# Last quarter of the first feed-forward: one product moved forward in idle banks, the last one on its own, its weight remainder made by GpSimd in pieces

## What was changed

In the last quarter of the first feed-forward the order of products becomes M1, M2, M6, M5, M3, M7, M4. M3 goes to banks 0 and 1, M4 to banks 2 and 3, both started afresh. M5 is no longer under M3, and M7 no longer under M4: VectorE adds M5 into its block and M3 in a second pass, and ScalarE copies the M7 banks into the last block, to which M4 is added. `w_lo` of M4 is made by GpSimd in four pieces, the roots of tokens 0 to 255 between the second and third; TensorE waits for piece after piece, and turns the first items before the last one. ScalarE makes `w_hi` of the first projection unit after the normalization instead of before it; its `w_lo` is waited for in pieces.

The diff, without the declarations of the semaphores:

```diff
@@ -100,6 +100,7 @@
 X_BANK, Y_BANK, W_BANK = 6, 4, 2
 PRODUCTS = ((OP_M1, X_BANK, True, 0), (OP_M2, W_BANK, True, 1), (OP_M6, X_BANK, False, 2), (OP_M5, Y_BANK, True, 3),
             (OP_M7, X_BANK, False, 0), (OP_M3, Y_BANK, False, 1), (OP_M4, X_BANK, False, 2))
+PRODUCTS_LAST = PRODUCTS[:4] + ((OP_M3, 0, True, 1), (OP_M7, X_BANK, False, 0), (OP_M4, W_BANK, True, 2))
 
 
 A11, A12A, A12B, A_S2, A_S1, A_S3, A_S4, A22 = range(1, 9)
@@ -380,6 +382,18 @@
 
             return 48 * (g - g // QUARTERS)
 
+        def halves_made(g):
+
+            return HALVES_Q * g - g // QUARTERS
+
+        def place_of(g, op):
+
+            return {OP_M3: OP_M7, OP_M7: OP_M3}.get(op, op) if g == QUARTERS - 1 else op
+
+        def op_bank(g, op):
+
+            return {o: b for o, b, _, _ in (PRODUCTS_LAST if g == QUARTERS - 1 else PRODUCTS)}[op]
+
         def op_source(u0, n):
 
             even, odd = raw[:, u0 % 2], raw[:, (u0 + 1) % 2]
@@ -388,7 +402,7 @@
         def reads(g, n, t=1):
 
             if g == QUARTERS - 1:
-                order = (READ_M2, READ_M7, READ_M3, READ_M4)
+                order = (READ_M2, READ_M3, READ_M7, READ_M4)
             elif g == 2 * QUARTERS - 1:
                 order = (READ_M1, READ_M2, READ_M6, READ_M5, READ_M7, READ_M3, READ_M4)
             else:
@@ -603,7 +617,7 @@
             four_rows(U_WO2, w_out_v, KT, 0)
             feed_forward(U_FF1, 0, *ff_v[0], [(sum_made, 1)])
             for b in range(2):
-                sp.wait_ge(w_lo_made, U_QKV2 + b - 2)
+                sp.wait_ge(w_lo_made, U_QKV2 - 1)
                 rows(0, 0, U_QKV2 + b, w_in2_v, 4 * b, 0, split=False)
             for b in range(2, 4):
                 rows(0, 0, U_QKV2 + b, w_in2_v, 4 * (b % 2), 512)
@@ -883,10 +897,26 @@
                         pool.wait_ge(w_lo_made, u + OP_M6 + 1)
                         t2_start(i + 1)
                         t2_add(i + 1, 0)
+                if u0 == U_FF1:
+                    last_product()
                 pool.wait_ge(w_lo_made, u0 + FF_OPS * QUARTERS)
 
+            def last_product():
+
+                u, src = U_QKV2 - 1, op_source(U_FF1, OP_M4)
+                pool.wait_ge(w_hi_made, u + 1)
+                for part in range(4):
+                    if part == 2:
+                        for t in range(2):
+                            ln_root(1, t)
+                    elif part == 3:
+                        pool.wait_ge(w_lo_made, u)
+                    cols = slice(512 * part, 512 * part + 512)
+                    pool.tensor_tensor(w_lo[:, u % 2, cols], src[:, cols], w_hi[:, u % 2, cols].bitcast(F32), ALU.subtract)\
+                        .then_inc(last_lo if part < 3 else w_lo_made, 1)
+
             feed_forward(U_FF1, 0, ff_v[0][1])
-            lo(U_QKV2, turn=1)
+            lo(U_QKV2, parts=last_lo)
             both_parts(U_QKV2 + 1, (2, 3))
             load_row(1, ln2_g)
             load_row(2, ln2_b)
@@ -1057,7 +1087,7 @@
             def ff_hi(u0, g, n):
 
                 i = g % QUARTERS
-                u = u0 + FF_OPS * i + n
+                u = u0 + FF_OPS * i + place_of(g, n)
                 if n < 4:
                     act.wait_ge(landed[(u0 + n) % 2], slot_landed(u0, i, n))
                 elif n in (OP_M1, OP_M2):
@@ -1102,8 +1132,8 @@
                 def copy_product(n, op, sign):
                     pair, half = c_block(n)
                     for t in range(2):
-                        act.wait_ge(ticks, 2 * (u + op) + 1 + t)
-                        act.activation(yacc[:, 2 * pair + t, 512 * half:512 * half + 512], bank[PRODUCTS[op - OP_M1][1] + t][:], ACT.Copy,
+                        act.wait_ge(ticks, 2 * (u + place_of(g, op)) + 1 + t)
+                        act.activation(yacc[:, 2 * pair + t, 512 * half:512 * half + 512], bank[op_bank(g, op) + t][:], ACT.Copy,
                                        scale=sign).then_inc(x_read, 1)
 
                 last = g == QUARTERS - 1
@@ -1123,12 +1153,17 @@
                 split_high(sq[:, 4:8, 0:256], 1)
                 if last:
                     copy_product(READ_M6, OP_M6, -1.0)
-                ff_hi(u0, g, OP_M7)
-                if last:
+                    ff_hi(u0, g, OP_M3)
+                    split_high(sq[:, 4:8, 256:512], 2)
                     copy_product(READ_M5, OP_M5, 1.0)
-                split_high(sq[:, 4:8, 256:512], 2)
-                ff_hi(u0, g, OP_M3)
-                ff_hi(u0, g, OP_M4)
+                    ff_hi(u0, g, OP_M7)
+                    ff_hi(u0, g, OP_M4)
+                    copy_product(READ_M4, OP_M7, 1.0)
+                else:
+                    ff_hi(u0, g, OP_M7)
+                    split_high(sq[:, 4:8, 256:512], 2)
+                    ff_hi(u0, g, OP_M3)
+                    ff_hi(u0, g, OP_M4)
                 if g % QUARTERS < QUARTERS - 1:
                     ff_hi(u0, g + 1, 0)
 
@@ -1364,9 +1399,9 @@
             affine_items(R_X1, T_X1, lambda k: mod[:, 48 + k:49 + k], lambda k: mod[:, 56 + k:57 + k], range(16))
             for i in range(QUARTERS):
                 feed_forward(U_FF1, i)
-            hi(U_QKV2)
             for t in range(2):
                 normalize(1, t, (0,))
+            hi(U_QKV2)
             normalize(1, 0, (1,))
             for js in (range(2), range(2, 16)):
                 affine_items(R_N2, T_N2, lambda k: mod[:, 64 + k:65 + k], lambda k: mod[:, 72 + k:73 + k], js)
@@ -1568,14 +1603,16 @@
 
                 pair, half = c_block(n)
                 for t in range(2):
-                    dve.wait_ge(ticks, 2 * (u + op) + 1 + t)
+                    dve.wait_ge(ticks, 2 * (u + place_of(g, op)) + 1 + t)
+                    if g == QUARTERS - 1 and op == OP_M7:
+                        dve.wait_ge(x_read, 7 + t)
                     if before is not None:
                         dve.wait_ge(c_read, reads(g, before, t))
-                    add(2 * pair + t, slice(512 * half, 512 * half + 512), bank[PRODUCTS[op - OP_M1][1] + t], n in (READ_M6, READ_M7))
+                    add(2 * pair + t, slice(512 * half, 512 * half + 512), bank[op_bank(g, op) + t], n in (READ_M6, READ_M7))
 
             def product_lo(u0, g, op):
 
-                u, src = u0 + FF_OPS * (g % QUARTERS) + op, op_source(u0, op)
+                u, src = u0 + FF_OPS * (g % QUARTERS) + place_of(g, op), op_source(u0, op)
                 dve.wait_ge(w_hi_made, u + 1)
                 for half in range(2):
                     cols = slice(1024 * half, 1024 * half + 1024)
@@ -1624,15 +1661,14 @@
                     split_low(g, A_S3, sq[:, 0:4, 256:512], 0)
                     product_lo(u0, g, OP_M5)
                     last(0)
-                    product_lo(u0, g, OP_M7)
-                    last(1)
                     split_low(g, A_S4, sq[:, 4:8, 0:256], 1)
                     product_lo(u0, g, OP_M3)
-                    dve.wait_ge(x_read, 6)
+                    last(1)
+                    split_low(g, A22, sq[:, 4:8, 256:512], 2)
+                    product_lo(u0, g, OP_M7)
+                    last(2)
                     read_product(u, g, READ_M7, OP_M7, add)
-                    split_low(g, A22, sq[:, 4:8, 256:512], 2)
-                    product_lo(u0, g, OP_M4)
-                    last(2)
+                    last(3)
                 else:
                     product_lo(u0, g, OP_M5)
                     read_product(u, g, READ_M6, OP_M6, add)
@@ -2032,20 +2068,28 @@
                     gate(READ_M2)
                 elif step == 1:
                     add_block(READ_M2, 9)
-                else:
-                    add_copied(READ_M3, OP_M3, 4)
-                    gate(READ_M3)
+                elif step == 2:
+                    ts, part = block_of(READ_M3)
+                    dve.wait_ge(x_read, 6)
+                    for t in (0, 1):
+                        ins = dve.tensor_tensor(yacc[:, t, part], yacc[:, t, part], bank[Y_BANK + t][:], ALU.add)
+                    link(ins)
+                    link(dve.tensor_tensor(yacc[:, ts, part], yacc[:, ts, part], row[:, 3, part].unsqueeze(1).broadcast_to([P, 2, 512]), ALU.mult))
+                    link(dve.tensor_tensor(x1[:, ts, part], x1[:, ts, part], yacc[:, ts, part], ALU.add))
+                    read_product(U_FF1 + FF_OPS * (QUARTERS - 1), QUARTERS - 1, READ_M3, OP_M3, gate_product)
+                    dve.wait_ge(c_read, reads(QUARTERS - 1, READ_M3))
                     add_block(READ_M3, 10)
-                    read_product(U_FF1 + FF_OPS * (QUARTERS - 1), QUARTERS - 1, READ_M4, OP_M4, gate_product)
                     shift(1, 0)
                     shift(1, 1)
+                else:
                     gate(READ_M7)
                     split_item(0, M_N2, lambda k: mod[:, 64 + k:65 + k])
                     split_item(1, M_N2, lambda k: mod[:, 64 + k:65 + k])
                     add_block(READ_M7, 11)
                     split_item(2, M_N2, lambda k: mod[:, 64 + k:65 + k])
```

(54 more changed lines are left out.)

## The program it belongs to

```python
# first block, its end
h = x * (1.0 + sc2) + sh2
ff = jnp.einsum('bsf,fd->bsd',
                jnp.square(jax.nn.relu(jnp.einsum('bsd,df->bsf', h, w_ff_in[l]))),
                w_ff_out[l])
x = layer_norm(DEEPNORM_ALPHA * x + (1.0 + g2) * ff, ln2_g[l], ln2_b[l])
# second block, its start
h = rms_norm_2(x, norm1_g[l])
p = jnp.einsum('bsd,de->bse', h, w_in[l])
```

## Where the time went without the edit

| what | value |
|---|---|
| median of three runs | 1368.27 us |
| profiled execution, its own time | 1367.54 us |
| its span | 1365.8 us |
| TensorE busy | 1328.8 us (97%) |
| VectorE busy | 837.0 us (61%) |
| ScalarE busy | 654.0 us (48%) |
| GpSimd busy | 627.0 us (46%) |
| last product of the first feed-forward, TensorE | 812.08 to 817.5 us |
| TensorE idle 817.5 to 834 us, by its own marks | 2.25, 0.32, 1.67 and 1.65 us |
| granted clock 820 to 825 us | 0.52 |
| granted clock 825 to 830 us | 0.80 |
| granted clock 830 to 835 us | 1.00 |

### Profiler output for the unedited kernel

One profiled execution on the slowest core, in us unless ns is written; L12 is line 12 of the kernel. 1 busy time (PEld: TensorE's weight loads), 2 busy tenths in 40 slices (PEclk: granted clock), 3 DMA queues, 4 the chain that ended last, 5 costly groups with the idle time before them and its releaser, 6 DMA issues.

```text
span 1365.8 us, 16549 instructions
## 1 busy us (share of the span) xinstructions
PE 1328.8 (97%) x6455; PEld 1092.0 (80%) x6455; DVE 837.0 (61%) x1141; ACT 654.0 (48%) x911; POOL 627.0 (46%) x497
## 2 busy tenths in 40 slices
PE   5999999999999999999999998999999999999999
PEld 5788778888878887888888876777788788888887
DVE  5676997689862667618168396747721651806337
ACT  0636445466773165445453556424534534535353
POOL 1453854433336765351534515953654535053440
PEclk9999999999999999999999999999999999999999
DMA  9443535756325526867669533234143685766953
GB/s 327 142 110 119 113 124 155 205 155 171 117 67 185 187 64 146 224 153 170 200 154 245 122 96 124 93 108 120 48 134 116 124 228 141 175 195 154 246 123 93
DMA packets 152765, 203.99 MB, mean 149 GB/s; under 512 B 12300, under 2 KB 96544, under 8 KB 151408
## 3 DMA queue, kind: packets, MB, share of 16 engines
q1 hardware_dynamic: 124320, 146.95, 34.5%
q0 software_dynamic: 19760, 49.53, 18.0%
q10 hardware_dynamic: 8608, 6.45, 2.0%
HBM read 190.17 MB, written 2.27 MB: 141 GB/s over the span
## 4 chain that ended last, share of the span: by engine, by line
PE 83%; DVE 6%; POOL 5%; ACT 2%; DMA 2%; issue 1%; SPq 0%; ACTq 0%; DVEq 0%; POOLq 0%
PE bank L2147 25%; PE bank L2149 24%; PE bank L2148 24%; POOL w_lo L699 3%; PE bank L2367 2%; DMA arena<-in_w_ada_dram 1%; POOL w_lo L838 1%; DVE tmp L1660 1%; PE bank L2377 1%; PE bank L2342 1%; PE bank L2567 1%; PE bank L2781 1%; PE bank L2380 1%; PE bank L2568 1%; DMA a_lo<-arena 1%
## 5 line engine op out<-in xcount | busy, mean ns | idle before, releaser
L699 POOL TENSOR_TENSOR w_lo<-raw,w_hi 128x512 fp32r<-128x512 f32 x176 | 259.0, 1502 | 265.6 <-ACT w_hi L948 265.5
L2147 PE MATMUL bank<-w_hi,a_hi 128*128 128x512 f32 x864 | 341.4, 395 | 9.1 <-POOL w_lo L699 4.9
L2149 PE MATMUL bank<-w_hi,a_lo 128*128 128x512 f32 x864 | 337.6, 391 | 0.0
L2148 PE MATMUL bank<-w_lo,a_hi 128*128 128x512 f32 x864 | 337.5, 391 | 0.0
L2147 PE MATMUL bank<-a_hi,w_hi 128*128 128x512 f32 (+1 forms) x832 | 320.9, 386 | 3.8 <-DVE a_lo L1454 1.7
L2149 PE MATMUL bank<-a_hi,w_lo 128*128 128x512 f32 (+1 forms) x832 | 317.1, 381 | 0.0
L2148 PE MATMUL bank<-a_lo,w_hi 128*128 128x512 f32 (+1 forms) x832 | 317.1, 381 | 0.0
L838 POOL TENSOR_TENSOR w_lo<-raw,w_hi 128x512 fp32r<-128x512 f32 x112 | 152.3, 1461 | 180.6 <-ACT w_hi L1074 180.6
L2147 PEld LDWEIGHTS bank<-w_hi,a_hi 128*128 128x128 f32 x864 | 162.9, 188 | 48.2 <-POOL w_lo L699 7.5
L2149 PEld LDWEIGHTS bank<-w_hi,a_lo 128*128 128x128 f32 x864 | 162.9, 189 | 34.8
L2148 PEld LDWEIGHTS bank<-w_lo,a_hi 128*128 128x128 f32 x864 | 163.1, 189 | 32.7
(11 more groups left out here) (277 smaller groups left out, 1706.1 us busy)
## 6 DMA issues: line engine op xcount, KB each, us to landing
raw<-in_w_mlp_dram SPq DMA_DIRECT2D x24, 1024.0 KB, 6.1
raw<-in_w_in_dram SPq DMA_DIRECT2D x23, 1024.0 KB, 5.2
arena<-in_w_ada_dram SPq DMA_DIRECT2D x20, 1024.0 KB, 7.2
raw<-in_w_ff_in_dram SPq DMA_DIRECT2D x16, 1024.0 KB, 8.6
arena<-in_w_ff_out_dram POOLq DMA_DIRECT2D x13, 1024.0 KB, 8.9
arena<-in_w_mlp_dram POOLq DMA_DIRECT2D x13, 1024.0 KB, 8.8
raw<-in_w_out_dram SPq DMA_DIRECT2D x12, 1024.0 KB, 5.9
raw<-in_w_in_dram SPq DMA_DIRECT2D x18, 512.0 KB, 6.1
```

The lines of the kernel that those rows point to most:

```text
L699: last = pool.tensor_tensor(w_lo[:, u0 % 2, cols], raw[:, u0 % 2, cols], w_hi[:, u0 % 2, cols].bitcast(F32), ALU.subtract)
L2147: pe.matmul(out_, hi_a, hi_b, start=start, stop=False, skip_group_check=resumed)
L2148: pe.matmul(out_, hi_a, lo_b, start=False, stop=False, skip_group_check=resumed)
L2149: return pe.matmul(out_, lo_a, hi_b, start=False, stop=stop, skip_group_check=resumed)
```

## On the chip

Slower: a run takes 0.53% more time than it did.

The changed kernel takes 1375.31 us (median of five runs, 1373.66 to 1376.51) against 1368.17 us before: 7.1 us slower, ratio 1.0053 with a 95% interval of 1.0042 to 1.0064. The profiled execution took 1374.21 us, the second fastest of the five. All times in this document are of undisturbed runs: of the twelve runs of the kernel before that were taken beside the last two variants, one took 2071.95 us at a mean granted clock of 0.607 and is left out.

What follows compares the result with a forecast made beforehand. TensorE was taken to bound the kernel, with VectorE setting the end of this stretch. 1368.3 + 1.6 (later last variance) + 0.5 (low clock) = 1370.4 us, range 1365.0 to 1373.8.

Steps and rivals of the forecast that it cites:

- one net sum, +1.4 us: VectorE from the last remainder to the last variance: one pass group given away, others added, net +1.4 us.
- the remainder given to GpSimd: VectorE ahead of the first items: GpSimd makes the last product's weight remainder, 2.35 us less for VectorE.
- a read pass and an add into `x1`: VectorE: two products reach their block separately, costing one more addition pass (1.30 us) and one more add (about 1.2 us).
- a gate for the last block: VectorE: the last block, copied seventh product plus last product, needs a gate of its own, 1.22 us.
- the 1.6 us forecast: VectorE's last variance for tokens 256 to 511 comes at about 833.0, 1.6 us later; TensorE resumes near 835.1.
- First item "near 822.3, about a microsecond earlier than now": Projection start: early turns and ScalarE's early conversion give the first item near 822.3; TensorE starts 1 us sooner.
- the last product to end near 822: TensorE, end of first feed-forward: last product starts at 812, stalls on GpSimd's pieces and ends near 822.
- The stall inside the last product: TensorE waits about 3.6 us for GpSimd's third and fourth remainder pieces, due near 818.4 and 820.1.
- The low clock, "may return for about 1 us": TensorE at the fifth item: wait grows from 1.65 to some 5 us, low clock may return about 1 us; 0.5 summed.
- the fifth and sixth: Products said to reach their block separately, costing VectorE an addition pass (1.30 us) and an add into x1 (about 1.2).

Runs made afterwards that it cites:

- the last two variants: Changed kernel without VectorE's two passes over the last block behind the first items, 1372.14 us; changed kernel with 26 matmuls filling TensorE's wait, 1373.00 us.

## Looking back

### Why the prediction was wrong

The forecast was 1370.4 us, a little slower than before and within 0.2%, with 1365.0 to 1373.8 as the range. Measured: 1375.31 us. It had the side right but not the size.

- **The main cause.** The projection takes its input in items, one k slice of one token pair at a time. VectorE needs 4.1 us more between the second item of the projection and the last LayerNorm variance (10.80 instead of 6.72 us), and TensorE has nothing to do until the fifth item, which VectorE makes behind that variance: its wait grew from 1.65 to 6.52 us and ended 4.23 us later. The last product, now apart and late, is added to its block (1.27 us) and the block is gated (1.39 us) behind the first items; before, one pass ahead of them did both. With these two passes left out, and the rest of the change in place, that stretch took 7.43 us and the kernel 1372.14 us instead of 1375.31.
- **What neither the forecast nor the runs took up: the fifth item waits for its place in VectorE's program, not for its input.** It belongs to tokens 0 to 255, and ScalarE's part of it was done at 829.05 us, 8.2 us before VectorE's last step for it began (837.22). Only the order of VectorE's program puts that step behind the variance and the normalization of tokens 256 to 511. No run here moved it forward, so what that would give is open.
- **The step that failed: one net sum, +1.4 us, for VectorE's whole stretch.** Its terms were the remainder given to GpSimd (-2.35), a read pass and an add into `x1` because M5 and M3 reach their block apart (+1.30 and +1.2), and a gate for the last block (+1.22). The first three lie ahead of the first item. No term said that the last product's own read (1.28 us) moves from ahead of the items to behind them. Kept apart, the same prices give 1.1 us less work ahead and 2.5 us more behind. VectorE could not turn the first into earlier items: its idle time just ahead of them grew from 0.76 to 2.11 us. Behind them nothing is idle, and the two passes there took 2.66 us. So the last variance came 4.2 us later (835.59 instead of 831.36), not the 1.6 us forecast.
- **Left out of the sum: VectorE beside GpSimd.** The two adds into `x1` behind the items took 1.77 and 2.17 us instead of 1.37 and 1.21, 1.4 us more, while GpSimd made pieces of the next weights. With 2.66 that is 4.0 of the 4.1 us. This part depends on the moment: with ScalarE's conversion moved back to its old place the two adds and the gate between them took 1.2 us less in sum, at 1374.87 us, and with TensorE's wait filled they took 0.7 us less.
- **First item "near 822.3, about a microsecond earlier than now".** It came at 823.39 against 823.25 before. The forecast expected the last product to end near 822, with ScalarE's conversion of the next weights last ahead of the item. The last product ended near 824.2: behind its stall the eight transposes that turn the first tokens, and about half of the last six matmuls, ran at the low clock. In four variants that kept the stall the low clock came at once behind it and TensorE's transposes set when ScalarE could begin the first item; with the conversion out of the way ScalarE still waited 2.94 us for them.
- **The stall inside the last product** was forecast at 3.6 us and measured at 3.82 us. That it is not the main cost was right. With the remainder back on VectorE the stall was 0.39 us and the kernel took 1376.05 us; with the roots behind the third piece no matmul waited for a piece and it took 1375.08 us. It is not shown to be free: in those four variants the second item came 1.1 us later than in the profiled changed kernel. The changed kernel's median is 1.1 us above its profiled run, and this may be why; no trace of a slower run of it was kept.
- **The low clock, "may return for about 1 us", half of it in the sum.** It was mis-sized. Before, the slow matmuls (0.43 us apart) stood ahead of the last wait, and the 1.65 us wait absorbed them. Now they stand behind it and are paid: 1.33 us from the fifth to the ninth item in the profiled execution, 1.4 to 2.2 us in the profiled variants that kept the wait open. With the wait filled by 26 matmuls the stretch took 6.81 us, as before the change, and the kernel 1373.00 us, part of which came from a shorter wait for GpSimd far behind.
- **Two slips.** The forecast's terms add to 1.4 us, yet it put the last variance 1.6 us later. The 0.2 us change nothing in the outcome. It also names the two products that reach their block apart the fifth and sixth; they are M5 and M3, the fourth and fifth in the new order.
- **What stays open.** The profiled pair is 6.67 us apart. Of this 5.56 us stand at the ninth item; 0.5 us more come near 898 us, where TensorE is slow again for some matmuls, 0.36 at a wait for a DMA near 937 us (0.70 instead of 0.36) and 0.26 at a wait for GpSimd near 1075 us (1.36 instead of 1.10). Why these last three grew is not shown. The passes and the low clock were measured one at a time, 3.2 and 2.3 us off the median of the changed kernel, or 2.7 and 1.9 us against their own runs of the kernel before; no kernel had both removed.

### What to carry to other kernels

Count a chain on each side of the point where it waits for another engine. Here work taken off ahead of such a point turned into idle time, and work added behind it was paid in full; one net figure hid this. Look also at what an item truly needs: a step that is ready early can still stand late in its engine's program. Taking two products out of shared accumulators left TensorE's work the same here and cost VectorE three passes (a read, an add and a gate); it also moved the read of the last product to the very end of the chain. A low clock costs nothing ahead of a wait that absorbs it (the 1.65 us wait before the change) and was paid behind the last one (1.33 us), so price a longer wait with the slow matmuls that follow it. Before a kernel time is put down to one part, compare the traces behind that part too: here a wait some 240 us further on changed by about as much as the part itself (1.2 against 1.37 us).

### What the runs showed of the hardware

- After 6.52 us without a matmul the first six or seven ran 0.43 us apart, then 0.23; the granted clock of 835 to 840 us was 0.50, the lower of TensorE's two levels, 1.2 GHz. After 4.64 us of idle time, with the copied block gated early, 11 were slow; after 3.07 us, with the two passes left out, seven. The length of the wait did not tell the length of the slow stretch.
- After the same stall of 3.8 us TensorE went on at 0.23 us per matmul in one profiled execution, that of the changed kernel, and at 0.43 in the four others that had it. In the first it fell to 0.43 about 1.5 us later, in the transposes.
- A VectorE pass of 128x1024 with both inputs in SBUF took 1.22 us alone and 2.09 to 2.21 us when it met a GpSimd piece in full; GpSimd's pair of pieces took 4.50 us then and 2.51 otherwise. VectorE's read of a product from a PSUM bank kept its 1.27 to 1.29 us beside the pieces. In the changed kernel a piece began at 830.20 and the pass at 831.23 took 2.17 us; with the two passes left out the pass began first, at 831.02, and took 1.22, and the piece behind it, at 831.22, took 2.17 instead of 1.3. The Trainium skill, page "SBUF — State Buffer", section "Who interferes with whom", says that a tensor_tensor with both inputs in SBUF contends with GpSimd's reads, and that the order of issue decides which of the two blocks. These numbers agree.
